# One gather object carried through three stages of a PEER decoder layer, each stage leaving its last head open

## The diff under test

One `Gather` (slots, `wanted`, `landed`, `u_used`, `slot_free`) is made ahead of routing and lives to the end of dense. What belongs to the way of summing is split off: `Combined` (dots, diagonals; routing and table) and `Accumulated` (dense). Heads are counted on: 0 to 7 in routing, 8 to 15 in table, from `CARRIED` = 16 in dense. Routing no longer finishes its head 7: it leaves the first half of that head's u rows gathered, and the table stage does the rest before and beside its own first head, copies block 0's sum and stores it. The table stage in turn gathers the first half of the u rows of dense's first head, between the two v halves of its own last head. Names `y_ps`, `h_first` now outlive routing; the arrays of the carried object are taken from the other end of the memory.

```diff
+            ga = Gather(carried, nc, experts, gates, expert_u[0], expert_v[0])
+            first = carried.enter_context(ExitStack())
+            by_diagonal = Combined(first, nc, ga)
...
+    def issue_head(self, pool, n, p, b, pairs):
+        self.issue(pool, self.u, n, p, half_slots(1))
+        self.issue(pool, self.v, n, p, half_slots(0))
+        self.stage(pool, n + 1, 1 - p, b, pairs)
+        self.issue(pool, self.u, n + 1, 1 - p, half_slots(0))
+        self.issue(pool, self.v, n, p, half_slots(1))
...
 routing, sync:
-            sp.wait_ge(y_copied, 1)
-            sp.dma_start(y_dram[0], y_sb[:, :]).then_inc(y_stored, 16)
-            sp.wait_ge(y_stored, 16)
 routing, gpsimd:
-            ga.issue_block(pool, 0)
+            ga.stage(pool, 0, 0, 0, 0)
+            ga.issue(pool, ga.u, 0, 0, half_slots(0))
+            with pool.Fori(0, HEADS // 2 - 1) as pair:
+                for p in range(2):
+                    ga.issue_head(pool, pair * 2 + p, p, 0, (pair * 2 + (p + 1)) * TOPK)
+            ga.issue_head(pool, HEADS - 2, 0, 0, (HEADS - 1) * TOPK)
 routing, tensor:
-            for j in range(TOPK):
-                ga.combine(pe, HEADS - 1, j, y_ps, last=True)
 routing, vector:
-            for half in range(2):
-                dots(HEADS - 1, half)
-                weigh(HEADS - 1, half)
-            dve.wait_ge(ga.slot_free, (HEADS + 1) * TOPK)
-            dve.tensor_copy(y_sb[:, :], y_ps[:, :, :].rearrange("p a n -> p (a n)")).then_inc(y_copied, 1)
 table, gpsimd:
-            ga.issue_block(pool, 1)
+            for n in range(HEADS - 1, 2 * HEADS):
+                ga.issue_head(pool, n, n % 2, (n + 1) // HEADS, (n + 1) % HEADS * TOPK)
 table, scalar:
+            by_diagonal.gelu(act, HEADS - 1, 0)
+            for j in half_slots(0):
+                by_diagonal.diagonal(act, HEADS - 1, j, ident)
+            by_diagonal.gelu(act, HEADS - 1, 1)
...
+                if m == 1:
+                    act.wait_ge(ga.slot_free, (HEADS + 1) * TOPK)
+                    act.copy(y_sb[:, :], y_first_ps[:, :, :].rearrange("p a n -> p (a n)")).then_inc(y_copied, 1)
 table, tensor:
+            for j in half_slots(0):
+                by_diagonal.combine(pe, HEADS - 1, j, y_first_ps)
...
 table, vector:
+            for half in range(2):
+                for j in half_slots(half):
+                    ga.dot(dve, HEADS - 1, j, h_first[:, :], by_diagonal.dots)
+                by_diagonal.weigh(dve, HEADS - 1, 0, (HEADS - 1) * TOPK, half)
             dve.wait_ge(h_loaded, 16)
 dense, gpsimd:
-            with pool.Fori(0, HEADS) as o:
+            ga.issue(pool, ga.u, CARRIED, 0, half_slots(1))
+            ga.issue(pool, ga.v, CARRIED, 0, range(TOPK))
...
+            for i in range(1, NGATHER):
+                unit(CARRIED + i, i, 0)
+            with pool.Fori(1, HEADS) as o:
                 for i in range(NGATHER):
```

More of the change, by code:

```diff
@@ L56 @@
 NGATHER = NB - NDENSE - 2
+CARRIED = 2 * HEADS
 NCHUNK = 4
@@ L136, in build @@
         gates = ctx.enter_context(nc.sbuf_tensor("gates", [P, NB, PAIRS], F32))
+        carried = ctx.enter_context(ExitStack())
         with ExitStack() as proj:
@@ L146, in build @@
                 mixer_block(nc, consts, w_proj, ident, eps, ss2, experts, gates, x1_dram, w_query, w_q_loaded)
-            routing_block(nc, w_proj, w_q_loaded, keysT, experts, gates, ident, eps, ss2, x1_dram, cond_dram,
-                          h_dram, hT_dram, y_dram, g_norm2, expert_u, expert_v)
-        table_block(nc, experts, gates, ident, h_dram, y_dram, table_dram, expert_u, expert_v)
+            ga = Gather(carried, nc, experts, gates, expert_u[0], expert_v[0])
+            first = carried.enter_context(ExitStack())
+            by_diagonal = Combined(first, nc, ga)
+            h_first = first.enter_context(nc.sbuf_tensor("h_first", [P, D], F32, side="right"))
+            y_ps = first.enter_context(nc.psum_tensor("y_ps", [P, 2, BANK], F32, side="right"))
+            routing_block(nc, ga, by_diagonal, h_first, y_ps, w_proj, w_q_loaded, keysT, experts, gates, ident, eps,
+                          ss2, x1_dram, cond_dram, h_dram, hT_dram, g_norm2)
+        table_block(nc, ga, by_diagonal, h_first, y_ps, experts, gates, ident, h_dram, y_dram, table_dram)
+        first.close()
         y_all = ctx.enter_context(nc.sbuf_tensor("y_all", [P, NB, D], F32))
@@ L152, in build @@
         gf = ctx.enter_context(nc.sbuf_tensor("gf", [P, D], F32))
-        dense_block(nc, experts, gates, ident, y_all, gt2, gf, h_dram, hT_dram, y_dram, table_dram, cond_dram,
+        dense_block(nc, ga, experts, gates, ident, y_all, gt2, gf, h_dram, hT_dram, y_dram, table_dram, cond_dram,
                     expert_u, expert_v, g_final)
+        carried.close()
         final_block(nc, y_all, gf, eps, x1_dram, out)
@@ L820, with __init__ @@
 class Gather:
-    def __init__(self, ctx, nc, tag, ring, parts, experts, gates, expert_u, expert_v):
+    def __init__(self, ctx, nc, experts, gates, expert_u, expert_v):
         def sb(name, shape, dt=F32):
-            return ctx.enter_context(nc.sbuf_tensor(f"{name}_{tag}", shape, dt))
+            return ctx.enter_context(nc.sbuf_tensor(name, shape, dt, side="right"))
         def sem(name):
-            return ctx.enter_context(nc.semaphore(f"{name}_{tag}"))
-        self.parts, self.width = parts, TOPK // parts
+            return ctx.enter_context(nc.semaphore(name))
         self.experts, self.gates, self.u, self.v = experts, gates, expert_u, expert_v
         self.slots = sb("slots", [P, TOPK, D])
[L838 to L845, removed]
+        self.wanted = sb("wanted", [P, NGATHER, TOPK], U32)
         self.staged = sem("staged")
@@ L857, in stage, with issue @@
         pool.wait_ge(self.staged, n + 1)
-    def issue(self, pool, table, n, p, half=0):
+    def issue(self, pool, table, n, p, slots):
         free = self.slot_free if table is self.u else self.u_used
-        for j in range(half * self.width, (half + 1) * self.width):
+        for j in slots:
             pool.wait_ge(free, n * TOPK + (j + 1))
@@ L869, in issue, with dot @@
                                     ).then_inc(self.landed[j], 16)
[L871 to L890, removed]
+    def issue_head(self, pool, n, p, b, pairs):
[4 more added lines that the diff above has]
+        self.issue(pool, self.v, n, p, half_slots(1))
+    def dot(self, dve, n, j, h, dots):
         dve.wait_ge(self.landed[j], 32 * n + 16)
@@ L894, in dot @@
         dve.tensor_tensor_reduce(out=slot, in0=slot, in1=h, scale=1.0, scalar=0.0, op0=ALU.mult, op1=ALU.add,
[L895 to L908, removed]
+                                 accum_out=dots[:, j:j + 1]).then_inc(self.u_used, 1)
+def half_slots(half):
+    return range(half * TOPK // 2, (half + 1) * TOPK // 2)
@@ new lines, with __init__, sb, gelu @@
+class Combined:
+    def __init__(self, ctx, nc, ga):
+        def sb(name, shape):
+            return ctx.enter_context(nc.sbuf_tensor(name, shape, F32, side="right"))
+        self.ga = ga
+        self.dots = sb("dots", [P, TOPK])
+        self.dots_gelu = sb("dots_gelu", [P, TOPK])
+        self.coef = sb("coef", [P, TOPK])
+        self.diag = sb("diag", [P, 4, P])
+        self.diag_ready = ctx.enter_context(nc.semaphore("diag_ready"))
+        self.gelu_done = ctx.enter_context(nc.semaphore("dots_gelu_done"))
+        self.coef_ready = ctx.enter_context(nc.semaphore("coef_ready"))
+    def gelu(self, act, n, half):
+        of = slice(half * TOPK // 2, (half + 1) * TOPK // 2)
+        act.wait_ge(self.ga.u_used, n * TOPK + (half + 1) * TOPK // 2)
+        act.activation(self.dots_gelu[:, of], self.dots[:, of], ACT.Gelu_apprx_tanh).then_inc(self.gelu_done, 1)
+    def weigh(self, dve, n, b, first_pair, half):
+        of = slice(half * TOPK // 2, (half + 1) * TOPK // 2)
+        dve.wait_ge(self.gelu_done, n * 2 + (half + 1))
+        dve.tensor_tensor(self.coef[:, of], self.dots_gelu[:, of],
+                          self.ga.gates[:, b, bass.ds(first_pair + half * TOPK // 2, TOPK // 2)],
@@ L918, in diagonal @@
+        act.wait_ge(self.ga.slot_free, n * TOPK + (j + 1 + TOPK - 4))
+        act.activation(self.diag[:, j % 4, :], ident[:, :], ACT.Copy, scale=self.coef[:, j:j + 1]
                        ).then_inc(self.diag_ready, 1)
@@ L922, in combine, with __init__, sb, gelu @@
         pe.wait_ge(self.diag_ready, n * TOPK + (j + 1))
-        pe.wait_ge(self.landed[j], 32 * n + 32)
+        pe.wait_ge(self.ga.landed[j], 32 * n + 32)
         for i in range(2):
-            ins = pe.matmul(y_ps[:, i, :], self.diag[:, j % 4, :], self.slots[:, j, i * BANK:(i + 1) * BANK],
+            ins = pe.matmul(y_ps[:, i, :], self.diag[:, j % 4, :], self.ga.slots[:, j, i * BANK:(i + 1) * BANK],
                             start=(first and j == 0), stop=(last and j == TOPK - 1))
-        ins.then_inc(self.slot_free, 1)
+        ins.then_inc(self.ga.slot_free, 1)
+class Accumulated:
+    def __init__(self, ctx, nc, ga):
```

(92 more changed lines are left out.)

66 lines of the change are left out of this document (27 added, 39 removed).

## What the kernel has to compute

```python
def peer_ffn(h, w_q, sub_keys, expert_u, expert_v):
    ...
    top_s, pos = lax.top_k(cand, TOPK)                       # TOPK = 16
    eidx = jnp.take_along_axis(cidx, pos, axis=-1)
    gates = jax.nn.softmax(top_s.astype(jnp.float32), axis=-1).astype(h.dtype)
    nb = T // TOKEN_BLOCK                                    # 8 blocks of 128 tokens
    def apply_block(args):
        hb, eb, gb = args
        u = expert_u[eb]
        act = jax.nn.gelu(jnp.einsum('thkd,td->thk', u, hb)) * gb
        return jnp.einsum('thk,thkd->td', act, expert_v[eb])
    ...
    x = x + gt2 * peer_ffn(h2, w_query[l], sub_keys[l], expert_u[l], expert_v[l])
return rms_norm(x, g_final)
```

## Where the time went without the edit

| | |
|---|---|
| time, median of 3 (lowest to highest) | 3315.84 us (3311.71 to 3319.88) |
| the profiled execution's span | 3318.2 us |
| PE busy | 2846.4 us (86%) |
| DVE busy | 2384.4 us (72%) |
| POOL busy | 1858.8 us (56%) |
| ACT busy | 620.9 us (19%) |
| DMA | 945.04 MB, mean 285 GB/s |

### Its profile

The page is one execution under the profiler, slowest core; times in us unless marked ns, Lnnn a source line. Parts: engine busy times, 40 slices in busy tenths (PEclk is TensorE's granted clock), DMA queues, the critical chain, the costliest instruction groups (busy, mean ns, idle before and its releaser), DMA issues. The chain is left out here.

```text
span 3318.2 us, 37668 instructions
## 1 busy us (share of the span) xinstructions
PE 2846.4 (86%) x10823; PEld 1653.4 (50%) x10823; DVE 2384.4 (72%) x5573; ACT 620.9 (19%) x1120; POOL 1858.8 (56%) x1833
## 2 busy tenths in 40 slices
PE   6779986666887886687986899999999999999994
PEld 1355654464665552443543455555555555555552
DVE  0189898389999995766774667767676776676766
ACT  1022221211112111322332111111111111111113
POOL 0077867024444444766765566666666666666761
PEclk9889998788999998888988899999999999999997
DMA  9500003126676666899898999999999999999994
GB/s 342 216 1 0 0 0 139 57 103 238 246 250 224 224 216 246 319 352 360 315 351 340 392 404 375 405 378 405 379 406 376 405 379 405 379 405 391 391 405 172
DMA packets 287199, 945.04 MB, mean 285 GB/s; under 512 B 27293, under 2 KB 64209, under 8 KB 284552
## 3 DMA queue, kind: packets, MB, share of 16 engines
q0 software_dynamic: 185376, 675.36, 53.8%
q1 hardware_dynamic: 101736, 268.60, 21.0%
HBM read 900.84 MB, written 43.02 MB: 284 GB/s over the span
## 5 line engine op out<-in xcount | busy, mean ns | idle before, releaser
L1618 PE MATMUL s_dense_ps<-hT_d,uT 128*128 128x384 f32 x2048 | 684.3, 488 | 0.0
L1627 PE MATMUL y_dense_ps<-v_tile,coef_dense 128*128 128x512 f32 x1536 | 680.5, 592 | 1.5 <-DVE coef_dense L1683 1.5
L867 POOL DMA_INDIRECT slots_d<-in_expert_v,wanted_d x384 | 492.8, 1283 | 214.3 <-DVE dots_d L894 115.4
L867 POOL DMA_INDIRECT slots_d<-in_expert_u,wanted_d x384 | 435.6, 1134 | 279.6 <-DVE y_all L935 169.2
L935 DVE SCALAR_TENSOR_TENSOR y_all<-slots_d,coef_d,y_all 128x1024 f32<-128x1024 f32 x384 | 497.3, 1295 | 29.5 <-DVE coef_dense L1683 13.4
L1618 PEld LDWEIGHTS s_dense_ps<-hT_d,uT 128*128 128x128 f32 x2048 | 380.5, 191 | 239.2 <-issue 2.9
L894 DVE CUSTOM_DVE_ANT_0 slots_d<-slots_d,h_d 128x1024 f32<-128x1024 f32 x384 | 446.7, 1222 | 36.6 <-DMA h_d<-h_scratch 21.2
L1627 PEld LDWEIGHTS y_dense_ps<-v_tile,coef_dense 128*128 128x128 f32 x1536 | 281.9, 190 | 308.7 <-issue 306.1
L925 PE MATMUL y_ps<-slots_r,diag_r 128*128 128x512 f32 x512 | 252.5, 657 | 115.6 <-ACT diag_r L917 106.8
L925 PE MATMUL y_ps_t<-slots_t,diag_t 128*128 128x512 f32 x512 | 255.5, 649 | 61.9 <-DMA slots_t<-in_expert_v,wanted_t 48.9
L867 POOL DMA_INDIRECT slots_r<-in_expert_u,wanted_r x128 | 157.1, 1227 | 266.1 <-PE y_ps L925 234.6
(11 more groups left out here) (207 smaller groups left out, 3397.1 us busy)
## 6 DMA issues: line engine op xcount, KB each, us to landing
u_tile<-in_expert_u SPq DMA_DIRECT2D x128, 512.0 KB, 9.9
v_tile<-in_expert_v SPq DMA_DIRECT2D x128, 512.0 KB, 7.8
table_scratch<-part SPq DMA_DIRECT2D x4, 6144.0 KB, 19.6
g_tile<-table_scratch SPq DMA_DIRECT2D x64, 384.0 KB, 10.2
w_ada_sb<-in_w_ada SPq DMA_DIRECT2D x8, 2048.0 KB, 13.3
w_out_sb<-in_w_ada SPq DMA_DIRECT2D x4, 2048.0 KB, 15.0
w_proj<-in_w_in SPq DMA_DIRECT2D x4, 2048.0 KB, 11.0
w_proj<-in_w_query SPq DMA_DIRECT2D x4, 2048.0 KB, 14.7
```

The lines of the kernel that those rows point to most:

```text
L867: pool.indirect_dma_start(self.slots[:, j, :], None, table, bass.IndirectOffsetOnAxis(ap=self.wanted[:, p, j:j + 1], axis=0)).then_inc(sel ...
L1618: ins = pe.matmul(s_ps[:, :], uT[:, s % 2, t, :], hT[:, t, :], start=(t == 0), stop=(t == DT - 1))
L1627: ins = pe.matmul(y_ps[d][i][:, :], coef[:, s % 2, d * P:(d + 1) * P], v_tile[:, s % RING, i * BANK:(i + 1) * BANK], start=first, stop=last)
```

## Forecast, written ahead of the run

The prediction took the stages before dense's steady part as bound by gather traffic on DMA, then TensorE. 9 + 8 = 17 us saved takes 3315.8 to 3299 us, 8 times in 10 between 3283 and 3314 us.

## Measured

The kernel needs nearly the same time, 0.26% more.

The changed kernel takes 3328.54 us (median of 17 runs, 3319.39 to 3334.99), the kernel before 3318.22 us in the same session (17 runs, 3311.71 to 3324.7). The ratio is 1.0026, with a 95% interval of 1.0018 to 1.0034: slower by about 9 us, where 17 us less was forecast. The profiled execution's span is 3322.1 us. It was timed at 3323.93 us, one of the quicker of the seventeen.

The account below looks back on a forecast made before the run.

Parts of the forecast that it names:

- 9 us at the first seam: Routing to table: gathers and table traffic start earlier, 6 to 11 us saved, setup, a copy and a store leave; counted 9 us.
- 8 us at the second: Table to dense: 10 us less in front of h_d, 2 us back in the table's tail, 8 us net.
- The table stage opens near 1290 us instead of 1332.: First seam: routing ends when TensorE is done, about 1288 us, and the table stage opens near 1290 us.
- The table's own traffic then runs 6 to 11 us earlier, and 9 us stay.: First seam: after 24 carried gathers, 12.6 MB, table traffic starts at 1321 to 1326 us against 1332; 9 us counted.
- The table stage is bound by the gather's traffic.: Table stage: DMA engines 0.94 busy at 347 GB/s, every compute engine idle for a part, so gather traffic bounds it.
- Eight slots less in front of h_d shorten dense's opening by 10 us.: Dense's opening: first dots wait 21.2 us for h_d; eight gathers already landed, 4.2 MB at 401 GB/s, save 10 us.
- 2 us of it are paid back in the table's tail.: Table's tail: last v half is issued eight gathers later and meets the last 6 MB store, costing 2 us.
- A start that is earlier stays earlier in dense.: Dense after its opening: TensorE busy 200 of 200 us at full clock, so an earlier start is kept; nothing else shortens.
- The rival that the prediction named: Both seams: later gathers push last v half and store back 10 us or more each, giving 3328 us; slower had 0.09.

## Afterwards

### Why the prediction was wrong

The change opens two stage boundaries, which are called seams here. At the first, routing leaves its last gathered head to the table stage; at the second, the table stage gathers eight slots of u rows for dense. The forecast was a gain of 9 us at the first seam and of 8 us at the second. The first gave nothing, and the second turned into a loss.

The main cause of the measured loss is at the second seam, in the table stage's tail. The changed kernel gathers the eight slots of u rows for dense ahead of the second half of v rows of the table's own last head, so those v rows are issued at 1780.5 to 1789.4 us, across the issue of the last 6 MB table store at 1786.06 us, and take a median of 18.2 us to land (up to 21.0), where the last v gathers before took 6.0 to 7.0 us. The last sum ends 30.4 us after that store's issue instead of 14.1 us, and dense opens 34.7 us after it instead of 19.5 us. Of the 16 us by which the sum is later, TensorE waits 8.7 us for v rows (5.78 and 2.95 us). Another 6.6 us are slower matmuls: the last 32 take 20.6 us instead of 14.0. Before, they ran without a wait at a granted clock of 1.00, the 2.4 GHz level; after the wait of 5.78 us the next four took 3.75 us at 0.50, the 1.2 GHz level, and the last sixteen 9.75 us at a mean of 0.73.

With both seams open the ratio to the kernel before is 1.0026. With only the second opened it is 1.0011 (3322.82 us), with only the first 1.0003 (3320.3 us), and with both open but the v rows gathered first 1.0009 (3319.71 us). The order of eight gathers is thus about 6 of the 9 us lost; by the two intervals, 2 to 10. The traces agree in size: from the last store to dense's first coefficients it was 68.6 us in the changed kernel and 63.2 us with the v rows first. The rest is not assigned. The two seams opened singly add up to a ratio of 1.0014, so a part that needs both open is not excluded. In the one trace of the changed kernel 5.9 us were lost up to the last table store, all of them behind the first one, but two kernels that do the same work differ by 3.3 us there.

What holds the rows up is how the DMA engines share their time between the store and the gathers. From 1790 to 1804 us they moved 112 packets of each, but a packet of the store had 49 KB and one of the gathers at most 4 KB, so the gathers got 31 GB/s where they had 412 GB/s just before the store. The store lost little by it: it landed in 19.9 us instead of 17.9. The Trainium skill, "DMA: Bandwidth & Descriptors", section "Queues, rings and completion order", says that each DMA engine takes turns between the queues that have work for it, a packet at a time. The trace agrees: in the profile's count one packet of the gathers, on the software queue, went with each packet of the store, on the hardware queue.

Point by point:

- *The table stage opens near 1290 us instead of 1332.* Right: 1285.6 us.
- *The table's own traffic then runs 6 to 11 us earlier, and 9 us stay.* The first half was about right, the second is a step that failed. The first coefficients of the table's first head came 5.2 us earlier, counted from routing's end (84.3 us against 89.5); the first store came at the same distance (164.7 and 164.9 us), and with only this seam opened the time did not move. Both kernels do the same work between routing's end and the first store:

```profile
1272.20:1437.10 164.90, 126.84 (x393) 66.61 (x391) 107.38 (x310) 45.25 (x81) 108.93 (x96) 0.87 0.82 292
```

```profile
1269.50:1434.20 164.70, 127.53 (x393) 65.91 (x391) 106.03 (x309) 45.68 (x82) 107.75 (x96) 0.88 0.83 291
```

  (First the kernel before, then the changed one: the window and its length, the busy us of TensorE's matmuls and weight loads, VectorE, ScalarE and GpSimd with their instructions, the granted clock, DMA busy share and GB/s. GpSimd issues 92 gathers in each, and DMA is busy 0.82 and 0.83.) The idle 32.5 us of the gather at the old seam (13.4 us for TensorE's slots, 19.1 us for the stage's end) became 24.3 us at the new one, and the rest went into waits inside the table stage: VectorE's waits for TensorE's quads rose from 11.9 to 28.8 us (1290 to 1440 us), and TensorE waited 24.8 us for the carried head's v rows. In the table's first unit the carried half stands ahead of the first quads: 23.8 us where the kernel before, which had nothing to combine there, took 11.5.
- *The table stage is bound by the gather's traffic.* Half right. The runs point to the gather's chain, in which slots come free only as TensorE combines them, and no share of a single engine shows it. When the table's quads (its one-hot matmuls, in groups of four) were put ahead of the carried half, in the kernel with the v rows first, the first unit fell to 11.5 us, but the gather stood still for 11.55 us and the kernel took 3328.97 us, ratio 1.0033 against 1.0009 without that move. That gap in the gather cost nearly its full length; a lead of the other engines was not kept. Which of the many small waits took the last 5 us of lead between the first coefficients and the first store was not settled.
- *Eight slots less in front of h_d shorten dense's opening by 10 us.* Right in direction, with another path than the one named. From opening to the first coefficients it was 47.6 us before and 33.9 us after, 13.7 us less. But the wait for h_d fell only from 21.2 to 17.9 us. The larger part came behind it, in TensorE's loads: before, it waited another 8.13 us for its second tile of u rows, which took 24.5 us to land, and after, that tile took 12.2 us and there was no such wait.

```profile
1840.30 1.11 PE L1610 MATMUL uT_ps<-ident,u_tile 128*128 128x128 f32 x4 [8.13 <-DMA u_tile<-in_expert_u]
```

- *2 us of it are paid back in the table's tail.* This is the term that was mis-sized: 15.2 us (34.7 minus 19.5), more than the 13.7 us gained in dense. With the v rows first it was still 8.5 us (28.0 minus 19.5). The sum was then ready almost as early as before, but the u rows for dense were now the ones behind the 6 MB store. The last of them landed at 1805.0 us, and GpSimd's DRAIN at the end of the stage, behind which dense opens, ended 3.9 us later, at 1808.9 us; the 6 MB store had landed at 1801.1 us. So a prefetch at the end of a stage was not free even behind the stage's own loads.
- *A start that is earlier stays earlier in dense.* Right, for a later start as well: from dense's first to its last coefficients it was 1421.5 us before and 1421.4 us after.
- The rival that the prediction named was gathers that push the last v half and the store back by 10 us or more each so that dense opens later than it gains, with 3328 us. That is near to what came, at 3328.54 us. The v half was that late; the store was issued 5.9 us later, counted from routing's end, and landed 2 us slower. That the number fits so well is partly luck.

### What to carry to other kernels

Work moved across a stage boundary gains only what was idle there on the resource that the next stage is short of: before counting an idle share of the old seam as gain, look at what the moved work will stand in front of on each engine's queue. When a prefetch for the next stage is put into the tail of this one, put it behind the tail's own last loads, and look for a large store that starts in the same few microseconds: a queue with small packets came nearly to a stop here beside a queue with packets twelve times as long. Look also at when the prefetch itself lands, as GpSimd did not leave the stage before its last gather had landed. A stage that is paced by a short ring of slots may keep no lead: measure where the lead is at two or three later marks before it is added to the sum.

### What the runs showed of the hardware

While a store with packets of 49 KB and gathers with packets of at most 4 KB were under way together, the DMA engines moved one packet of each in turn: 5.51 MB of the store and 0.43 MB of the gathers in 14 us. A gather issued behind the start of the store then took 20.7 to 22.6 us to land in the four kernels that have such gathers, instead of 6 to 7 us.

GpSimd's DRAIN at the end of a stage ended only after its last gather had landed: 2.9 us after it at the end of the table stage in the kernel before (1786.3 against 1783.4 us), 3.9 us in the changed kernel (1814.3 against 1810.3 us) and 3.9 us with the v rows first, where dense waited for it.

The issue of one gather on GpSimd took 0.94 us in most places and up to 1.99 us while VectorE ran the dot products, in the table stage and in dense. In the timeline of the kernel after:

```profile
1292.56 1.22 DVE L877 CUSTOM_DVE_ANT_0 slots<-slots,h_first 128x1024 f32<-128x1024 f32 x1
1292.61 1.99 POOL L861 DMA_INDIRECT slots<-in_expert_u,wanted  x1 [0.30 <-issue]
...
1308.04 0.94 POOL L861 DMA_INDIRECT slots<-in_expert_v,wanted  x1 [0.31 <-issue]
```

In a run of such issues one comes every 2.29 us, while a dot product starts every 1.145 us, and the dot products keep their 1.22 us. The Trainium skill, "SBUF — State Buffer", section "SBUF: two separate sides", says that VectorE and GpSimd share one pair of ports, that a VectorE operation with two inputs in SBUF holds it for the whole instruction against a GpSimd operation that reads SBUF, and that the other engine is fully blocked meanwhile. The dot product has two inputs in SBUF and the gather's issue reads its row numbers there; the trace agrees in that only the gather's issue grows, by 1.05 us, about one dot product. No run here took the dot products away to show it alone.
